# One-hot matrices of the expert layer laid out with the token innermost

**Profile.** One profiled execution on the slowest core, in us unless ns is written; L12 is line 12 of the kernel. 1 busy time (PEld: TensorE's weight loads), 2 busy tenths in 40 slices (PEclk: granted clock), 3 DMA queues, 4 the chain that ended last, 5 costly groups with the idle time before them and its releaser, 6 DMA issues.

```text
span 3358.0 us, 42266 instructions
## 1 busy us (share of the span) xinstructions
PE 3283.6 (98%) x15516; PEld 2683.6 (80%) x15516; DVE 2173.8 (65%) x4132; ACT 1086.2 (32%) x1497; POOL 1900.6 (57%) x1211
## 2 busy tenths in 40 slices
PE   7999899999999999999999999999999999999998
PEld 3887678888788887888888778888888887888887
DVE  7887522888454225999996330888545224999997
ACT  3217632333344222222223333333334322222222
POOL 0002243477888724877762453377888733888871
PEclk9999999999999999999999999999999999999999
DMA  8771171468989966999993220366569956999995
GB/s 288 262 275 39 64 283 35 140 151 233 237 170 176 211 205 246 370 365 376 381 366 128 101 113 1 133 150 148 139 152 180 179 163 211 366 362 370 368 374 204
DMA packets 551170, 732.02 MB, mean 218 GB/s; under 512 B 253362, under 2 KB 386099, under 8 KB 534324
## 3 DMA queue, kind: packets, MB, share of 16 engines
q1 hardware_dynamic: 395316, 527.52, 48.4%
q0 software_dynamic: 118784, 134.68, 15.6%
q10 hardware_dynamic: 36864, 67.13, 5.5%
HBM read 609.35 MB, written 119.80 MB: 217 GB/s over the span
## 4 chain that ended last, share of the span: by engine, by line
PE 94%; DVE 3%; ACT 1%; issue 1%; DMA 1%; another core or an unknown queue 0%; SPq 0%; POOLq 0%; POOL 0%; DVEq 0%; ACTq 0%
PE ps L1514 42%; PE ps L1558 30%; PE ps L1474 5%; PE ps L1286 5%; PE ps L1423 4%; PE ps L1534 1%; PE ps L1464 1%; PE ps L1328 1%; PE ps L1340 1%; PE ps L1369 1%; DMA modall<-in_w_mod 1%; PE ps L1201 0%; DVE xm L1810 0%; PE ps L1412 0%; PE ps L1238 0%
## 5 line engine op out<-in xcount | busy, mean ns | idle before, releaser
L1657 POOL DMA_INDIRECT G_scratch<-pick,gidx x512 | 882.4, 1723 | 281.2 <-issue 205.6
L1514 PE MATMUL ps<-xhi,Uhi 128*128 128x512 f32 x2048 | 800.6, 391 | 2.4 <-DVE Ulo L2011 2.4
L1514 PE MATMUL ps<-xhi,Ulo 128*128 128x512 f32 x2048 | 797.3, 389 | 0.0
L1514 PE MATMUL ps<-xlo,Uhi 128*128 128x512 f32 x2048 | 796.6, 389 | 0.0
L2011 DVE TENSOR_TENSOR Ulo<-Uraw,Uhi 128x1024 fp32r<-128x1024 f32 x230 | 281.5, 1225 | 578.4 <-ACT Uhi L1071 538.0
L1558 PE MATMUL ps<-Vhi,Hhi 128*128 128x512 f32 x1536 | 600.0, 391 | 7.7 <-DVE Hlo L2220 4.1
L1558 PE MATMUL ps<-Vhi,Hlo 128*128 128x512 f32 x1536 | 599.7, 390 | 2.6 <-issue 1.7
L1558 PE MATMUL ps<-Vlo,Hhi 128*128 128x512 f32 x1536 | 599.8, 390 | 1.1 <-issue 1.0
L1134 ACT CAST Vhi<-Vraw 128x1024 fp32r<-128x1024 f32 x256 | 269.6, 1054 | 775.6 <-PE ps L1558 610.9
L1664 POOL DMA_INDIRECT picked<-act_scratch,aidx x256 | 380.7, 1487 | 236.4 <-DMA act_scratch<-act_st 159.0
L1093 ACT ACTIVATE act_st<-ps 128x512 f32<-128x512 f32 x256 | 153.2, 598 | 941.9 <-DMA act_scratch<-act_st 613.2
(11 more groups left out here) (300 smaller groups left out, 4005.7 us busy)
## 6 DMA issues: line engine op xcount, KB each, us to landing
Uraw<-in_UT SPq DMA_DIRECT2D x128, 1024.0 KB
Vraw<-in_V SPq DMA_DIRECT2D x256, 512.0 KB
act_scratch<-act_st ACTq DMA_DIRECT2D x256, 256.0 KB
act<-act_scratch SPq DMA_DIRECT2D x256, 192.0 KB
modw<-in_w_mod SPq DMA_DIRECT2D x80, 512.0 KB, 4.7
G_scratch<-zeros SPq DMA_DIRECT2D x32, 1024.0 KB
Gin<-G_scratch SPq DMA_DIRECT2D x256, 128.0 KB
ring<-in_query SPq DMA_DIRECT2D x8, 2048.0 KB, 8.2
```

What stands on the lines that cost most here:

```text
L1514: mm = nc.tensor.matmul(up_bank(m), w, x[:, k, :], start=(k == 0 and j == 0), stop=(k == KT - 1 and j == 2))
L1657: nc.gpsimd.indirect_dma_start(G_dram[layer].rearrange("m p (t o) -> (m p t) o", o=1), bass.IndirectOffsetOnAxis(ap=gidx[r][:, h * TOPK + ...
```

**Timings so far.**

| | us |
|---|---|
| median of 3 runs | 3350.04 |
| lowest, highest | 3346.39, 3355.65 |
| span of the profiled execution, which is also its time | 3358.0 |
| TensorE busy in it | 3283.6 (98%) |
| VectorE busy | 2173.8 (65%) |
| GpSimd busy | 1900.6 (57%) |
| ScalarE busy | 1086.2 (32%) |
| share of TensorE in the chain that ended last | 94% |
| of this, the one-hot products (L1534) | 1% |

**Computes.**

```python
s = jnp.einsum("thpd,hpkd->thpk", q, sub_keys)
s1, i1 = lax.top_k(s[:, :, 0], PEER_TOPK)          # 16 of 128 first keys
s2, i2 = lax.top_k(s[:, :, 1], PEER_TOPK)          # 16 of 128 second keys
cand = (s1[..., :, None] + s2[..., None, :]).reshape(PEER_BLOCK, PEER_HEADS, PEER_TOPK * PEER_TOPK)
sc, flat = lax.top_k(cand, PEER_TOPK)
e = (take_along_axis(i1, flat // PEER_TOPK) * N_KEYS + take_along_axis(i2, flat % PEER_TOPK))
g = jax.nn.softmax(sc, axis=-1)
a = jax.nn.gelu(jnp.einsum("thkd,td->thk", u_emb[e], xb))
return jnp.einsum("thk,thkd->td", (g * a), v_emb[e])
```

**Change tried.** The one-hot matrices and the parts that they are built from are laid out with the token as the innermost dimension instead of the key. The building passes then read and write 16-bit rows with step one, for which the row of key numbers is first written out once for each of eight tokens (`iotaR`). The parts are prepared for all 128 tokens at once, before the first batch, instead of for two halves. TensorE reads the matrices of one token with a step of eight elements, 16 bytes.

```diff
-        hot_hi = sb("hot_hi", 140, [P, 2, P // 2, NHI], F16)
-        hot_lo = sb("hot_lo", 143, [P, P // 2, TOPK], F16)
-        hot_at = sb("hot_at", 145, [P, P // 2, NHI], F16)
-        Ahot = [sb(f"Ahot{n}", at, [P, 2, TOK, P], F16) for n, at in enumerate((148, 156, 180))]
-        Bhot = [sb(f"Bhot{n}", at, [P, TOK, P], F16) for n, at in enumerate((154, 162, 184))]
+        hot_hi = sb("hot_hi", 118, [P, 2, NHI, P], F16)
+        hot_lo = sb("hot_lo", 122, [P, TOPK, P], F16)
+        hot_at = sb("hot_at", 126, [P, NHI, P], F16)
+        iotaR = sb("iotaR", 128, [P, P, TOK], F16)
+        Ahot = [sb(f"Ahot{n}", at, [P, 2, P, TOK], F16) for n, at in enumerate((148, 156, 180))]
+        Bhot = [sb(f"Bhot{n}", at, [P, P, TOK], F16) for n, at in enumerate((154, 162, 184))]
...
-        iotah = sb("iotah", 139, [P, P], F16)
...
                                 mm = nc.tensor.matmul(hot_bank(half)[:, t % 4 * P:(t % 4 + 1) * P],
-                                                      Bhot[b % 3][:, t, :], Ahot[b % 3][:, w, t, :],
+                                                      Bhot[b % 3][:, :, t], Ahot[b % 3][:, w, :, t],
                                                       start=(w == 0), stop=(w == 1))
...
-                    step(nc.vector.tensor_copy(iotah[:, :], iota[:, :]))
+                    step(nc.vector.tensor_copy(iotaR[:, :, :], iota[:, :].unsqueeze(2).to_broadcast([P, P, TOK])))
...
-                def hot_parts(half):
-                    cols = slice(half * P // 2, (half + 1) * P // 2)
-
-                    at_least(dve, hot_ready, layer * NB + half * NB // 2)
-                    nc.vector.tensor_tensor(hot_lo[:, :, :],
-                                            iota16[:, :].unsqueeze(1).to_broadcast([P, P // 2, TOPK]),
-                                            pickT[:, 1, cols].unsqueeze(2).to_broadcast([P, P // 2, TOPK]),
-                                            ALU.is_equal)
-                    shape = [P, P // 2, NHI]
...
+                def hot_parts():
+                    shape = [P, TOPK, P]
+                    nc.vector.tensor_tensor(hot_lo[:, :, :], iota16[:, :].unsqueeze(2).to_broadcast(shape),
+                                            pickT[:, 1, :].unsqueeze(1).to_broadcast(shape), ALU.is_equal)
+                    shape = [P, NHI, P]
+                    step(nc.vector.tensor_tensor(hot_at[:, :, :], iota8[:, :].unsqueeze(2).to_broadcast(shape),
+                                                 pickT[:, 0, :].unsqueeze(1).to_broadcast(shape), ALU.is_equal))
                     for w in range(2):
                         last = nc.vector.tensor_tensor(hot_hi[:, w, :, :], hot_at[:, :, :],
-                                                       wpart[:, w, cols].unsqueeze(2).to_broadcast(shape),
-                                                       ALU.mult)
+                                                       wpart[:, w, :].unsqueeze(1).to_broadcast(shape), ALU.mult)
                     step(last)
...
-                    t0 = b % (NB // 2) * TOK
-                    shape = [P, TOK, P]
+                    cols = slice(b * TOK, (b + 1) * TOK)
                     nc.vector.tensor_tensor(
-                        Bhot[b % 3][:, :, :], iotah[:, :].unsqueeze(1).to_broadcast(shape),
-                        pick2[:, b * TOK:(b + 1) * TOK].unsqueeze(2).to_broadcast(shape), ALU.is_equal)
-                    shape = [P, TOK, NHI, TOPK]
+                        Bhot[b % 3][:, :, :], iotaR[:, :, :],
+                        pick2[:, cols].unsqueeze(1).to_broadcast([P, P, TOK]), ALU.is_equal)
+                    shape = [P, NHI, TOPK, TOK]
                     for w in range(2):
                         last = nc.vector.tensor_tensor(
-                            Ahot[b % 3][:, w, :, :].rearrange("p t (a b) -> p t a b", b=TOPK),
-                            hot_hi[:, w, t0:t0 + TOK, :].unsqueeze(3).to_broadcast(shape),
-                            hot_lo[:, t0:t0 + TOK, :].unsqueeze(2).to_broadcast(shape), ALU.mult)
+                            Ahot[b % 3][:, w, :, :].rearrange("p (a b) t -> p a b t", b=TOPK),
+                            hot_hi[:, w, :, cols].unsqueeze(2).to_broadcast(shape),
+                            hot_lo[:, :, cols].unsqueeze(1).to_broadcast(shape), ALU.mult)
                     last.then_inc(hot_ready, 1)
...
-                    if m in (HOTS_AT - 2, HOTS_AT + NB - 2):
-                        hot_parts((m - HOTS_AT + 2) // NB)
+                    if m == HOTS_AT - 2:
+                        hot_parts()
```

More of the change, by code:

```diff
@@ L2140, in hot_weights @@
                     step(nc.vector.tensor_tensor(wpart[:, 1, :], wleft[:, :], wpart[:, 0, :], ALU.subtract))
-                def hot_parts(half):
-                    cols = slice(half * P // 2, (half + 1) * P // 2)
-                    at_least(dve, hot_ready, layer * NB + half * NB // 2)
-                    nc.vector.tensor_tensor(hot_lo[:, :, :],
-                                            iota16[:, :].unsqueeze(1).to_broadcast([P, P // 2, TOPK]),
-                                            pickT[:, 1, cols].unsqueeze(2).to_broadcast([P, P // 2, TOPK]),
-                                            ALU.is_equal)
-                    shape = [P, P // 2, NHI]
-                    step(nc.vector.tensor_tensor(hot_at[:, :, :], iota8[:, :].unsqueeze(1).to_broadcast(shape),
-                                                 pickT[:, 0, cols].unsqueeze(2).to_broadcast(shape),
-                                                 ALU.is_equal))
+                def hot_parts():
[5 more added lines that the diff above has]
+                                                 pickT[:, 0, :].unsqueeze(1).to_broadcast(shape), ALU.is_equal))
                     for w in range(2):
                         last = nc.vector.tensor_tensor(hot_hi[:, w, :, :], hot_at[:, :, :],
-                                                       wpart[:, w, cols].unsqueeze(2).to_broadcast(shape),
-                                                       ALU.mult)
+                                                       wpart[:, w, :].unsqueeze(1).to_broadcast(shape), ALU.mult)
                     step(last)
```

**Outcome.** Run time went up by 3.4%.

| | before | after |
|---|---|---|
| median of four runs, us | 3350.47 | 3466.95 |
| lowest, highest | 3346.39, 3355.65 | 3464.71, 3469.23 |
| ratio, 95% interval | | 1.0344, 1.0329 to 1.0358 |

The change makes the kernel 116.5 us slower. The prediction had said 3377 us and at most 3396.

A forecast was written before the change was run, and what follows sets the result against it. The prediction took TensorE to bound both stretches where the change acts, with VectorE's gain worth nothing. It summed 3350 + 28 = 3378 us and predicted 3377 us, 3346 to 3396, with a chance of 0.60 for slower.

The forecast's parts named there:

- VectorE's gain: Building passes on VectorE: 1217 to about 690 ns, freeing some 50 us in 96 passes, worth nothing as VectorE waits for ScalarE.
- the longer preparation: Ahead of the first batch, once per layer: some 3 us more on VectorE, inside its slack.
- the price of the step: TensorE's 512 one-hot products, both operands read with a step of 16 bytes: 0 to 89 us more, 28 us likeliest.
- the count of elements: One-hot products on TensorE: if only this matters, a product stays at 54 ns and the added time is 0.
- the span of addresses: One-hot products on TensorE: 128 columns over 2048 bytes, as in an L1514 product every 0.23 us; cost at most 89 us.
- half the rate: One-hot products on TensorE: taken as likeliest between the two bounds, 28 us more.
- The lines of 16 bytes: TensorE's reads with a step: a skill page wants two hits per line for full bandwidth; here each line gives one element.

**Why the prediction was wrong.**

- **The main cause.** TensorE is the engine that sets the end, and reading the moving 16-bit operand of the one-hot products (the one whose columns it takes one after the other, against the weights loaded before) with a step of 16 bytes makes each product about four times as long: a batch of 16 takes 3.56 us instead of 0.87. With TensorE's reads set side by side, and all else of the change kept, the kernel took 3350.0 us, 1.0003 of before (0.9993 to 1.0013); with only the weights read with the step, 3354.6 us (both read other elements than the result needs, so only their times count). So 112 of the 116.5 us hang on the moving operand's step. Of the whole loss 86.1 us lie in the batches themselves, and most of the rest in a lower clock behind them.
- **That VectorE's gain is worth nothing: right.** The prediction said the building passes would fall from 1217 to about 690 ns and that nothing would follow, because VectorE waits for ScalarE in that stage. They fell to 686 ns, and the kernel that keeps them but reads side by side has the time of before. (It set the 50 us that both layers free against the 117 us of idle time of the first alone, whose passes freed 25.5 us.)
- **That the longer preparation fits into VectorE's slack: right.** The prediction gave the preparation ahead of the first batch some 3 us more on VectorE. In the first layer it grew from 3.2 to 4.8 us, and writing out the key numbers from 0.2 to 0.7. It brought no wait: TensorE waited 1.5 us for VectorE's rest of U, against 2.4 before.
- **That the price of the step lies with TensorE: right; its size: wrong.** The prediction had bounds from 0 to 89 us, one from the count of elements and one from the span of addresses, and took half the rate as likeliest, 28 us, with nothing from a row to prefer it. Its range ended at 3396 us, 46 us over before, and so left out the upper half of its own bounds without a reason. (The factors that it shows, 512 x 0.17, give 87 us and not 89.) The batches cost 86.1 us more, close to the upper bound. That this bound came close is chance: its reason, the span of addresses, is refuted, since with the weights side by side a step of 16 elements took 3.50 us for a batch where a step of 8 took 3.43.
- **The step that was missing: the clock.** The prediction counted only the one-hot products themselves. In the changed kernel the granted clock fell to 0.50 (1.2 GHz) in 17 stretches of the two one-hot stages while TensorE was busy without a break, and the dense products with U in them started every 0.42 us instead of every 0.23, which cost 25.4 us. Another 4.8 us went to the first dense product behind each batch. With each pair of products of the kernel before issued four times over, side by side, the batches were equally long (3.56 us), the clock stayed at 1.00, and the kernel took 3436.2 us: 85.7 us for the length alone. So the clock falls with the slow reads and not with the length of a batch; by what in them stays open.
- **The lines of 16 bytes.** The prediction named the Trainium skill's page "SBUF — State Buffer" (section "Door 1: The DMA port swizzle"), by which lines of 16 bytes give full bandwidth from two hits each. That 16-byte lines are what counts agrees with the runs (the cost rises up to a step of 16 bytes and stops there). Two hits were not enough: with a step of 8 bytes, two elements to a line, a batch took 1.78 us, twice that of side by side, and of the steps tried only 4 bytes came near the full rate (0.92 us; 1.36 with 6 bytes). Here the measurement decides.

**What to carry to other kernels.**

A layout that makes the building engine faster moves the step to whoever reads it; count the reads on the engine that sets the end first, and if only one operand can stay side by side there, let it be TensorE's moving one. In these runs a step in the weights was nearly free and a step in the moving operand cost in proportion to the bytes from 4 up to 16. When products get slow while TensorE stays busy, look at the granted clock of the stretch behind them too: here it was over a fifth of the loss (25.4 of 116.5 us).

**What the runs showed of the hardware.**

- With the weights side by side, a product with 128 moving columns of 16 bits takes 54 ns with a step of 1 element and 57 with 2 (0.92 / 16), then 85, 111, 137, 163, 189 and 214 ns with steps of 3 to 8, and 219 ns with 16.
- Weight loads with a step of 8 grew from 98 to 147 ns in the records but cost only 0.15 us in a batch of 16; in the trace they run beside the products.
- A TensorE that the profile shows as 100% busy lost its clock: 17 stretches at 0.50 (1.2 GHz) in the one-hot stages of the changed kernel, each beginning within 1 us of the end of a batch of slow reads; none with four times as many products, read side by side, in batches of the same length.
